# The first pair of the later FFNs done plainly in a hybrid decoder layer

### What is the reference?

```python
def swiglu(h, w_gate, w_up, w_down):
    return (jax.nn.silu(h @ w_gate) * (h @ w_up)) @ w_down

# D_MODEL 1024, D_FF 2816, x (2, 8192, 1024) float32
x = x + 0.5 * swiglu(rms_norm(x, ffn1_norm[l]), ffn1_w_gate[l], ffn1_w_up[l], ffn1_w_down[l])
h = rms_norm(x, mix_norm[l])
z = h @ w_in[l]
...
x = x + mixed @ w_out[l]          # sliding-window attention and a short convolution
x = x + 0.5 * swiglu(rms_norm(x, ffn2_norm[l]), ffn2_w_gate[l], ffn2_w_up[l], ffn2_w_down[l])
return rms_norm(x, final_norm)
```

### Which lines change?

In the three later FFNs pair 0 is done with eight block products, without sums of its weights. First comes its first tile, with the row statistics of the second tile inside it; then products 1 and 2 of pairs 1 and 2; then the second tile of pair 0. The PSUM banks of the split pairs are dealt out anew. The sum `h_sums()[3]`, which overwrites a block of the second tile's rows, comes after pair 0. The weight sums made before the FFN starts are those of pair 1's gate weight (`w_early`) in place of both weights of pair 0. FFN 1 of the first stage keeps its order.

```diff
--- before.py
+++ after.py
@@ -408,6 +408,11 @@
                 bg.pop(0)[1]()
 
         low = []
+        early = set()
+
+        def w_early(n):
+            early.add(n)
+            w_sums(n)
 
         def drain_low(k):
             for _ in range(k):
@@ -598,7 +603,7 @@
                         return inst
                     S.op("pe", mm, reads=[w.k(wi), hq.k(2 * half + t)], writes=[PB(b)])
 
-            LB = [(0, 3), (1, 4), (2, 5)]
+            LB = {1: (2, 5), 2: (0, 3)}
 
             def part1(j, ng, nu):
 
@@ -619,12 +624,7 @@
             def pair(j, ng, nu, split):
                 a0, b0, c0, a1, b1, c1 = 0, 1, 2, 3, 4, 5
                 if split:
-                    b0, b1, c0, c1 = [(0, 3, 6, 7), (1, 4, 2, 5), (0, 3, 6, 7)][j]
-                    if j == 0:
-                        need(("t", 2))
-                        part1_out(1)
-                    if j == 1:
-                        part1_out(2)
+                    b0, b1, c0, c1 = {1: (6, 7, 0, 3), 2: (1, 4, 2, 5)}[j]
                     put(ps[b0], PB(b0), p1b[2 * j][:], p1b[2 * j].k())
                     put(ps[b1], PB(b1), p1b[2 * j + 1][:], p1b[2 * j + 1].k())
                 else:
@@ -689,10 +689,13 @@
                 for fh in range(2):
                     gplain(ng, fh, fh, t)
                     gplain(nu, 3 + fh, fh, t)
-                    s = next_sl()
-                    silu(s, ps[fh], PB(fh))
-                    amul(j, 2 * fh + t, ps[3 + fh], PB(3 + fh), s)
+                    plain_out(j, fh, t, fh, 3 + fh)
                     drain(3)
+
+            def plain_out(j, fh, t, b, b1):
+                s = next_sl()
+                silu(s, ps[b], PB(b))
+                amul(j, 2 * fh + t, ps[b1], PB(b1), s)
 
             def halo_gu(j, ng, nu):
                 need(("h", "h"))
@@ -740,7 +743,8 @@
 
                 if j < NPAIR:
                     for n in (base + 2 * j, base + 2 * j + 1):
-                        w_sums(n, not has_halo)
+                        if n not in early:
+                            w_sums(n, not has_halo)
             base = st_["consumed"]
             kind, nlead = lead
             if kind == "plain":
@@ -756,18 +760,35 @@
                 halo_gu(1, *get(1))
                 fin_pair(1)
             else:
-                for j in range(nlead):
-                    part1(j, *get(j))
-                    if j == 0:
-                        lead_mid()
-                    if j == 1:
-                        need(("t", 1))
-                        part1_out(0)
-                for j in range(1, nlead):
-                    ahead(j)
-            for j in range(0 if kind == "split" else nlead, NPAIR):
-                if kind != "split" or j + 1 >= nlead:
-                    ahead(j + 1)
+                ng, nu = get(0)
+                need(("h", 0))
+                gplain(ng, 0, 0, 0)
+                gplain(nu, 3, 0, 0)
+                lead_mid()
+                gplain(ng, 1, 1, 0)
+                gplain(nu, 4, 1, 0)
+                drain(4)
+                plain_out(0, 0, 0, 0, 3)
+                plain_out(0, 1, 0, 1, 4)
+                drain(1)
+                part1(1, *get(1))
+                part1(2, *get(2))
+                need(("h", 1))
+                part1_out(1)
+                gplain(ng, 1, 0, 1)
+                gplain(nu, 4, 0, 1)
+                plain_out(0, 0, 1, 1, 4)
+                drain(1)
+                part1_out(2)
+                drain(2)
+                gplain(ng, 2, 1, 1)
+                gplain(nu, 5, 1, 1)
+                plain_out(0, 1, 1, 2, 5)
+                fin_pair(0)
+                ahead(1)
+                bg.append(h_sums()[3])
+            for j in range(1 if kind == "split" else nlead, NPAIR):
+                ahead(j + 1)
                 pair(j, *get(j), kind == "split" and j < nlead)
                 between(j)
 
@@ -1292,9 +1313,7 @@
                 if o in (2, 5, 7):
                     release(1)
                 if o == 2:
-                    n = st_["consumed"]
-                    w_sums(n)
-                    w_sums(n + 1)
+                    w_early(st_["consumed"] + 2)
 
 
         def load(dst, src, sem, wk, eng="sp", extra=()):
@@ -1435,7 +1454,7 @@
                 sq_step(NSQ)
                 flush_pend()
                 assert not jobs
-                bg.extend(h_sums()[1:4])
+                bg.extend(h_sums()[1:3])
             if first:
                 def between2(j):
                     if j == 1:
@@ -1468,9 +1487,7 @@
                             fin_bg.append(lambda kc=kc, r=r: fin_mul(0, x, kc, t, r))
                     return f
                 ffn(st, "2", x, ("split", 3), lead_mid2, between2, False, pj, after_mm2, stat_done(0, fin_later(0)), stat_done(1, fin_later(1)), nop)
-                for n in later_sums:
-                    w_sums(n)
-                    w_sums(n + 1)
+                w_early(later_sums[0] + 2)
             else:
                 def fin_now(t, x=x):
                     def f(r):
```

### Where does the old version spend its time?

One profiled execution on the slowest core, in us unless ns is written; L12 is line 12 of the kernel. 1 busy time (PEld: TensorE's weight loads), 2 busy tenths in 40 slices (PEclk: granted clock), 3 DMA queues, 4 the chain that ended last, 5 costly groups with the idle time before them and its releaser, 6 DMA issues.

```text
span 1222.1 us, 18339 instructions; the slowest of 8 cores (1211.1 to 1222.1 us)
## 1 busy us (share of the span) xinstructions
PE 1140.3 (93%) x6012; PEld 525.2 (43%) x6012; DVE 735.9 (60%) x1359; ACT 481.5 (39%) x827; POOL 98.6 (8%) x182
## 2 busy tenths in 40 slices
PE   3999999999998989999998999999999898999995
PEld 0445555445444434444443444444444333444442
DVE  2466658453335686677474778764434577675944
ACT  4344442123344445453415454312344444544112
POOL 1000001010000001011010110101100001010110
PEclk9999999999999999999999999999999999999998
DMA  8544545559111339546264556754921134545553
GB/s 187 106 82 76 82 82 109 86 88 164 32 25 18 53 63 218 99 76 102 48 104 82 106 121 139 138 134 77 171 42 18 18 52 72 102 77 93 78 95 138
DMA packets 36859, 111.63 MB, mean 91 GB/s; under 512 B 3616, under 2 KB 13984, under 8 KB 36000
## 3 DMA queue, kind: packets, MB, share of 16 engines
q0 software_dynamic: 31584, 88.62, 43.7%
q1 hardware_dynamic: 4752, 20.78, 5.0%
q10 hardware_dynamic: 432, 1.07, 0.3%
HBM read 190.67 MB, written 8.39 MB: 163 GB/s over the span
## 4 chain that ended last, share of the span: by engine, by line
PE 78%; DVE 7%; DMA 6%; issue 4%; ACT 3%; DVEq 0%; POOL 0%; SPq 0%; ACTq 0%; POOLq 0%
PE psall L584 37%; PE psall L851 13%; PE psall L984 10%; PE psall L1255 4%; DMA w_sb<-wf 3%; PE psall L814 3%; PE psall L596 2%; PE psall L549 2%; PE psall L707 2%; DMA w_sb<-wm 2%; DVE w_sb L380 1%; DMA x_sb<-xs 1%; PE psall L1139 1%; PE psall L1140 1%; DVE u_sb L515 1%
## 5 line engine op out<-in xcount | busy, mean ns | idle before, releaser
L584 PE MATMUL psall<-hq_sb,w_sb 128*128 128x512 bf16 x1344 | 308.8, 380 | 10.5 <-DMA w_sb<-wf 3.9
L584 PE MATMUL psall<-ht_sb,w_sb 128*128 128x512 bf16 x1008 | 232.7, 379 | 12.9 <-DVE w_sb L380 6.7
L584 PEld LDWEIGHTS psall<-hq_sb,w_sb 128*128 128x128 bf16 x1344 | 129.7, 98 | 175.3 <-issue 25.9
L380 DVE TENSOR_TENSOR w_sb<-w_sb 128x512 bf16<-128x512 bf16 (+1 forms) x480 | 185.8, 414 | 22.9 <-DMA w_sb<-wf 2.2
L515 DVE TENSOR_TENSOR u_sb<-psall,u_sb 128x512 f32<-128x512 f32 x168 | 115.9, 691 | 122.3 <-ACT u_sb L512 105.6
L363 POOL DMA_DIRECT2D w_sb<-wf x148 | 82.8, 560 | 971.8 <-DVE a_sb L526 311.7
L584 PEld LDWEIGHTS psall<-ht_sb,w_sb 128*128 128x128 bf16 x1008 | 95.8, 98 | 135.5 <-issue 26.4
L512 ACT ACTIVATE u_sb<-psall 128x512 f32<-128x512 f32 x168 | 100.3, 597 | 133.7 <-PE psall L584 126.9
L542 ACT ACTIVATE sq_sb<-x_sb 128x512 bf16<-128x512 f32 x112 | 68.0, 627 | 193.5 <-DVE x_sb L718 141.5
L984 PE MATMUL psall<-hq_sb,w_sb 128*128 128x512 bf16 x544 | 126.3, 386 | 6.7 <-DMA w_sb<-wm 3.4
L851 PE MATMUL psall<-a_sb,w_sb 128*128 128x512 bf16 x528 | 122.4, 379 | 2.2 <-DVE x_sb L718 1.7
(11 more groups left out here) (100 smaller groups left out, 881.3 us busy)
## 6 DMA issues: line engine op xcount, KB each, us to landing
w_sb<-wf POOLq DMA_DIRECT2D x128, 512.0 KB, 7.0
w_sb<-wm POOLq DMA_DIRECT2D x16, 768.0 KB, 15.0
outT<-x_sb SPq DMA_DIRECT2D x16, 512.0 KB, 3.8
w_sb<-wf POOLq DMA_DIRECT2D x20, 384.0 KB, 8.3
x_sb<-xs SPq DMA_DIRECT2D x2, 2048.0 KB, 20.3
x_sb<-xs SPq DMA_DIRECT2D x6, 512.0 KB, 14.3
eb_sb<-biasT SPq DMA_DIRECT2D x2, 1024.0 KB, 6.6
mk_sb<-maskT SPq DMA_DIRECT2D x2, 1024.0 KB, 12.1
```

Source lines behind the costliest of these rows:

```text
L380: S.op("dve", lambda e: e.tensor_tensor(out=w[:, o, 0:c], in0=w[:, i0, 0:c], in1=w[:, i1, 0:c], op=op), reads=[w.k(i0, slice(0, c)), w.k(i ...
L584: inst = e.matmul(ps[b], lhsT=w[:, wi, c * 128:(c + 1) * 128], rhs=h_op(which, c)[0], start=(start and c == 0), stop=(c == 3), skip_group_ ...
```

### How fast was the old version?

| | |
|---|---|
| time, median of 3 runs | 1224.03 us (1222.75 to 1225.24) |
| time of the profiled execution | 1223.74 us |
| its span on the slowest core | 1222.1 us |
| spans of the eight cores | 1211.1 to 1222.1 us |
| TensorE matmul busy | 1140.3 us, 93%, 6012 instructions |
| VectorE busy | 735.9 us, 60% |
| ScalarE busy | 481.5 us, 39% |
| GpSimd busy | 98.6 us, 8% |
| chain that ended last | 78% TensorE, 7% VectorE, 6% DMA, 4% issue, 3% ScalarE |

### What was predicted before the run?

TensorE was taken to set the pace, losing 29 us in three leads. Gains net of extra matmuls, 4.1 us in each FFN 2 and 4.2 in the later FFN 1, summed to 12.4 us: 1212 us predicted, range 1206 to 1220.

### Faster or slower?

The edit saved 0.88% of the run time.

The changed kernel takes 1212.53 us (median of 4 runs, 1211.93 to 1212.85) against 1224.1 us before. The ratio is 0.9912, with a 95% interval of 0.99 to 0.9925: 11.6 us less. Spans of the eight cores are 1200.3 to 1210.4 us in the profiled execution.

A forecast was written before the change was run, and what follows sets the result against it.

The forecast's parts named there:

- VectorE's smaller load: In each lead, VectorE loses the eight weight sums and four adds of pair 0; no time given for this alone.
- What bounds: In the three leads TensorE sets the pace and falls 135 matmuls, 29 us, behind its steady rate.
- The cost of the extra matmuls: In each of three FFNs, eight matmuls are added: 24 x 0.215 = 5.2 us.
- The row work under cover: In the leads, tile 1's h_mul and sums of h fit under first-tile products of pairs 1 and 2; no separate size.
- The bank wait: In the leads, TensorE's 1.4 us wait for a silu that holds a bank should go too.
- The stalls that are left: 2.5 us in each FFN 2, mostly the up weight's sums at pair 1's start; 6.6 us in FFN 1.
- The later FFN 1: Its lead: DMA waits of 3.9 us and clock dip partly stay; 12.5 us lost goes to 1.7 + 6.6, gain 4.2.
- The other side: Waits only move, to DMA and the start of pair 1: about 1228 us; chance of slower 0.04.

### Why was the prediction right?

**Main cause.** Pair 0 no longer needs a sum, neither of its weights nor of the rows. TensorE has 96 matmuls, 20.6 us, before the first product that needs one, where it had 48, and by then VectorE has made most of the sums. In the lead of the last FFN 2 (its first three pairs) TensorE's waits fell from 6.2 us to 2.1 us, at a price of 1.7 us of extra matmuls. It is the order and not VectorE's smaller load: with the eight weight sums of pair 0 put back on VectorE in each of the three FFNs, their results unused, the changed kernel took 1213.4 us, against 1212.5 without them and 1224.1 before. (The 12 adds saved, too, were not put back.) The order has to keep first-tile work ahead of the second tile: with the same instructions, but the second tile of pair 0 directly behind its first, the kernel took 1225.3 us. TensorE then waited 4.9 us for the second tile's rows in each FFN 2, and ran at a lower clock behind that. What each single wait that went was worth in the FFN 2 leads was not tested one by one.

- **What bounds.** The prediction said that TensorE sets the pace and that the three leads lose 135 matmuls, 29 us. After the change they lose 54, 11.6 us, while steady pairs are unchanged. The leads, from the first matmul to near the end of pair 2, went from 43.8, 46.4 and 43.5 us to 40.4, 41.6 and 40.2, 11.5 us in all, and the time fell by 11.6.

- **The cost of the extra matmuls.** 24 at 0.215 us, 5.2 us, was taken off. The page counts 24 more, and 17.4 us of removed loss less 5.2 is 12.2, near the measured 11.6.

- **The row work under cover.** It was said that the second tile's rows and their sums would be made under the first-tile products of pairs 1 and 2. The rows were: VectorE was done with them 1.2 us before TensorE wanted them. Of the sums only the first was; the next two came under the second tile of pair 0, and the last behind pair 0. TensorE waited for none of them, as pair 0 no longer uses them.

- **VectorE's smaller load.** The prediction named it beside the cover. It is the lesser part. The weight sums put back, 9.9 us of VectorE work, cost 0.9 us: in FFN 2 they fill 4.0 us in which VectorE waited for the row statistics. Leaving the sums out of the kernel before brought 4.8 us, without any extra matmuls; the two do not add up, as in the old order VectorE is late and in the new one it is not.

- **The bank wait.** "The bank wait should go too": the 1.4 us wait for a silu went, but it was not worth 1.4 us in each lead by itself. Freeing the bank early in the kernel before gave 1223.7 against 1223.5 us; in FFN 2 0.9 and 0.3 us of other waits stood in its place, and in the later FFN 1 1.5 us more of waiting for weight sums.

- **The stalls that are left.** The estimate was 2.5 us in each FFN 2 and 6.6 us in FFN 1, 11.6 in all. The counts of matmuls give 3.2, 3.4 and 4.9 us, 11.6 in all: the sum held by luck, as the terms were off and cancelled. Each FFN 2 lead gained 3.4 and 3.3 us, not 4.1, and FFN 1 gained 4.9, not 4.2. The place was wrong as well: the sums of the up weight cost 0.5 us at the start of pair 1, and the larger wait, 1.6 us, comes at the start of pair 2, where the kernel before had 1.3. The rows read from the kernel before already showed that wait.

- **The later FFN 1.** The prediction took from the profile's core that three DMA waits of 3.9 us are what this lead loses by, and expected part of them and of the clock dip to stay. The same view of that core has as much again in other waits, which it left out:

```profile
PE psall L584 <- DVE w_sb L380: 3.0, 4, 1.3
PE psall L584 <- ACT sl_sb L518: 1.4, 1, 1.4
```

And the core was not typical: the DMA waits are 0.9 us in the mean over the cores, and seven of the eight waited 2.1 us for an add on VectorE behind a sum of the rows. After the change the waits in the mean over the cores are 0.1 us for the add in place of 1.9, 2.1 for weight sums in place of 3.0, none for the silu, and 0.7 for DMA in place of 0.9 (0 to 2.5 us a core); the clock of that lead is full on all cores, where it had been so on one. So little of the gain of 4.9 us is shorter DMA waits; most is VectorE's lateness and the clock. The weights are still the next bound: with only that add moved ahead in the kernel before, the wait for it was 1.0 us or gone, the slow clock stayed on one core alone, and yet the time did not change (1223.6 against 1223.8 us), as DMA waits rose to 3.4 us in the mean. That the 32 first-tile matmuls on the first two weights, in place of 16, keep them from rising so is read from the traces and not tested by itself; how much of the 4.9 us each part brings was not taken apart further.

- **The other side.** It was said to come out at about 1228 us if the waits only moved, to DMA and to the start of pair 1. They did not, in this order. An order with the same extra matmuls that makes a new wait, for the second tile's rows, came to 1225.3 us.

### What carries over to other kernels?

When a first block of matmuls needs sums that another engine is late with, do that block without them, even at the price of a few more matmuls, and keep first-tile work ahead of a second tile whose statistics come late. Judge a wait by what would end next if it went: one of 1.4 us was taken away alone here and one of 2.1 us was shortened, and neither gave anything. Look at such a wait on all cores, as the slowest core showed another than the other seven. Less work for an engine pays only where that engine is late at that point; here the same sums were worth 4.8 us in one order and 0.9 us in the other.

### What did the runs show of the hardware?

A single wait can cost TensorE more than its own length. With the second tile at once, TensorE idled 4.0 us and then had a mean granted clock of 0.71 over the next 9 us: part of that stretch was at 1.2 GHz, with matmuls 0.427 us apart, and the rest at 2.4 GHz, with matmuls 0.216 us apart. In the later FFN 1 of the kernel before, the 11 or 12 matmuls behind a wait of 2.1 to 2.4 us took 4.2 to 4.4 us on seven of the eight cores and 2.9 us on the eighth; with the adds moved ahead, 11 or 12 behind a wait of 1.0 to 1.7 us took 2.9 us. A wait of 2.1 us does not bring this each time: with the weight sums left out of the kernel before, five cores had the same wait there, and the clock stayed full on all five. The waits of 1.1 to 1.6 us in the leads of FFN 2 had no such effect, before or after. The Trainium skill, page "TensorE: Matmul & The Clock Gate", section "What's actually happening", states that a gate in front of the array sets the clock by how busy it has been, at half or full rate and nothing between; the traces agree, with matmuls 0.427 us apart and then 0.216.
